# Two blocks' rows of peer_v multiplied on TensorE from a stream of the table, in place of gathered rows

## The chip, the cores and the metric

One core of a Trainium2 chip runs the whole kernel. The metric is the device time of one execution in microseconds; of the kernel before, three runs gave a median of 4606.37 us (4596.55 to 4611.54).

## What is computed

One decoder layer for 512 prompt tokens and 32 sample tokens (8 sequences of 4), width 2048, everything in float32. Two token mixers (attention and a linear recurrence) are merged and projected; then comes the layer that matters here, PEER, a lookup among 16384 experts, and a last RMSNorm. In the reference, for a block of tokens `xt`:

```python
    eid = jnp.take_along_axis(cid, sel, axis=-1).reshape(t, PEER_HEADS * PEER_TOPK)
    gate = jax.nn.softmax(best, axis=-1).reshape(t, PEER_HEADS * PEER_TOPK)
    u = p['peer_u'][eid]
    act = jax.nn.gelu(jnp.einsum('tkd,td->tk', u, xt).astype(F32), approximate=False)
    coef = (gate * act).astype(xt.dtype)
    return jnp.einsum('tk,tkd->td', coef, p['peer_v'][eid])
```

Each token picks 128 experts (8 heads of 16). An expert's number is 128 * i1 + i2, with i1 and i2 found by two searches among 128 keys. For each pick a row of 2048 numbers (8 KB) is taken from `peer_u` and one from `peer_v`; both tables have 16384 rows, 134 MB each. The result is added to the residual `h`, normed and written out.

## The kernel before, in words

All tiles are views of one SBUF area (`area`), and eight PSUM banks (`PS`). Tokens lie in five blocks: prompt blocks 0 to 3 of 128 tokens and block 4 with the 32 sample tokens. Group 0 is blocks 0 and 1, group 1 is blocks 2, 3 and 4. Stages 1 to 8 (projection, recurrence, attention, merge, output projection, norm, expert search) run for group 0, then for group 1; stage 9 runs last, for all. Each stage is a block of five instruction streams (SP for loads and stores, GpSimd, ScalarE, TensorE, VectorE) written out by hand, with semaphores between them; there is no planner, and the order in each stream is the order in the source.

Experts' rows are handled by columns. A column is one pick of all 128 tokens of a block: `fetch_rows` (L213) issues on GpSimd's queue one indirect DMA that gathers 128 rows of 8 KB, one to a partition, into a slot of `ring` (six slots of 2048 words). `use_rows` (L224) takes the columns in the same order on VectorE: a u column is multiplied with the block's normed tokens `Xn` and summed to one number a token (L230); a v column is multiplied with the coefficient and added to the block's sum, which starts from the residual (L236). `use_some(v, n)` takes the next n. `s_row` says that a slot has landed, `s_used` counts the columns used; column c is fetched when column c - 6 is used.

For the 32 sample tokens the 128 picks are spread over four groups of 32 partitions, so block 4 has 32 columns; its four partial sums are added by TensorE with a selection matrix (L1533, L1536).

There are 1088 columns in all, in an order fixed by `U_AT`, `V_AT` and `place` (L196 to L211): u of blocks 0 and 1 (0 to 255), v of 0 and 1 (256 to 511), u of 2, 3, 4 (512 to 799), v of 2, 4, 3. Between u and v of a block, `gelu` (ScalarE, L249) and `coefs` (VectorE, L254) turn the products into coefficients. In stages 1 to 7 of group 1 some columns are used in each step (numbers handed to the stages), beside that group's matmuls. What is left when group 1's expert lists are known is stage 9.

Stage 9 (L1483 to L1583) before: VectorE computes `Xn` of blocks 2 and 3 (L1556), uses the rest of the v columns of blocks 0 and 1, then u of blocks 2 and 3, `Xn` of block 4 (L1562, L1565), `finish(0)`, `finish(1)`, u of block 4, and v of blocks 2, 4 and 3 with the finishes between. `root` (ScalarE, L1500 and L1502) sums the squares of a finished block and takes the root, `finish` (VectorE, L1548 and L1551) norms it, and SP stores it. SP has nothing else to do in stage 9 than to load `final_g` and store five results; TensorE has the sixteen small products of block 4.

## Time and profile before

| | |
|---|---|
| median of three runs | 4606.37 us |
| the profiled execution: time, span | 4601.2 us, 4599.4 us |
| stage 9 (from 2724.4 us) | 1875 us of the span |
| VectorE busy, share of the span | 3156.1 us, 69% |
| GpSimd busy | 2336.2 us, 51% |
| TensorE busy | 2256.9 us, 49% |
| ScalarE busy | 382.4 us, 8% |
| moved by DMA | 1449.84 MB, 1208.03 of them on GpSimd's queue |

The busy shares are means over stages with different limits: stages 1 to 8 have TensorE's matmuls, stage 9 has almost none. PE is TensorE, PEld its weight loads, DVE VectorE, ACT ScalarE, POOL GpSimd; SPq is SP's DMA queue. PEclk and "clock" are the granted clock of TensorE as a share of 2.4 GHz; 0.50 is its lower level, 1.2 GHz. The DMA share is the mean busy share of the core's 16 DMA engines (it can read slightly over 1). A row `A <-B` with a time in brackets says how long the engine stood idle before, and what ended it.

### The profile page before, as it was taken

How to read it: one execution, taken by the hardware profiler on the slowest of the kernel's cores; microseconds unless marked ns; L12 is line 12 of the kernel's file. 1: busy time of each engine (PE TensorE's matmuls, PEld its weight loads, DVE VectorE, ACT ScalarE, POOL GpSimd, SP SyncE). 2: the span in 40 equal slices, each digit the busy share in tenths (PEclk: the TensorE clock that was granted, in tenths of full speed). 3: DMA queues.
4: the chain of work that ended last, by engine and by line, in shares of the span. 5: the costliest groups of instructions: out<-in, count | busy, mean ns of one | idle time of the engine just before them, and what ended most of it. 6: DMA issues, size and time to landing. Idle time of an engine off the chain costs nothing. (4 is left out here: it accounts for less than half of the span.)

```text
span 4599.4 us, 26445 instructions
## 1 busy us (share of the span) xinstructions
PE 2256.9 (49%) x9593; PEld 1661.3 (36%) x9593; DVE 3156.1 (69%) x3880; ACT 382.4 (8%) x791; POOL 2336.2 (51%) x1124
## 2 busy tenths in 40 slices
PE   7989999698578888788886920000000000000000
PEld 6868888676443334566664710000000000000000
DVE  2340002849864445655576799999999999999998
ACT  2420001012221111000001000000000000000000
POOL 0000000035334442544464028888888888888887
PEclk9999999899888888899998955555555555555555
DMA  4334544379768776999898329999999999999999
GB/s 158 126 110 150 161 146 139 129 289 402 280 262 333 323 323 257 364 361 361 326 396 336 117 97 416 422 422 419 422 419 405 422 422 422 420 421 419 415 422 376
DMA packets 386117, 1449.84 MB, mean 315 GB/s; under 512 B 21558, under 2 KB 239319, under 8 KB 240611
## 3 DMA queue, kind: packets, MB, share of 16 engines
q0 software_dynamic: 161280, 1208.03, 63.8%
q1 hardware_dynamic: 223918, 239.76, 15.9%
q8 instruction: 76, 1.25, 0.1%
q10 hardware_dynamic: 788, 0.36, 0.0%
q14 instruction: 55, 0.44, 0.0%
HBM read 1441.23 MB, written 6.83 MB: 315 GB/s over the span
## 5 line engine op out<-in xcount | busy, mean ns | idle before, releaser
L219 POOL DMA_INDIRECT area<-in_peer_u_dram,area x544 | 1113.8, 2047 | 1613.9 <-POOLq L1322 906.5
L219 POOL DMA_INDIRECT area<-in_peer_v_dram,area x544 | 1175.6, 2161 | 552.9 <-DVE area L236 346.0
L236 DVE SCALAR_TENSOR_TENSOR area<-area 128x2048 f32<-128x2048 f32 x544 | 1279.0, 2351 | 84.7 <-DMA area<-in_peer_v_dram,area 14.1
L230 DVE CUSTOM_DVE_ANT_0 area<-area 128x2048 f32<-128x2048 f32 x544 | 1233.4, 2290 | 138.7 <-DMA area<-in_peer_u_dram,area 137.8
L1536 PE MATMUL PS<-area 128*32 128x512 f32 x8 | 6.3, 967 | 1535.9 <-DVE area L236 1535.9
L1536 PEld LDWEIGHTS PS<-area 128*32 128x32 f32 x8 | 1.2, 167 | 1541.6 <-DVE area L236 1537.6
L1121 PE MATMUL PS<-area 128*128 128x256 f32 (+1 forms) x2048 | 485.7, 401 | 37.1 <-DMA area<-in_w_in_dram 32.1
L1121 PEld LDWEIGHTS PS<-area 128*128 128x128 f32 x2048 | 397.9, 195 | 123.2 <-DMA area<-in_w_in_dram 33.9
L1170 DVE TENSOR_TENSOR area<-area,PS 128x256 f32<-128x256 f32 (+1 forms) x32 | 14.0, 438 | 454.2 <-PE PS L1131 454.2
L1206 PE MATMUL PS<-area 128*128 128x256 f32 (+1 forms) x1280 | 283.7, 384 | 31.1 <-DMA area<-in_w_out_dram 27.7
L547 PE MATMUL PS<-area 128*128 128x256 f32 (+1 forms) x1280 | 286.6, 386 | 14.7 <-DMA area<-in_w_in_dram 14.7
L1131 PE MATMUL PS<-area 128*128 128x256 f32 (+1 forms) x1024 | 244.5, 401 | 51.9 <-DMA area<-in_w_lru_up_dram 51.9
L1206 PEld LDWEIGHTS PS<-area 128*128 128x128 f32 (+1 forms) x1280 | 224.9, 177 | 89.9 <-DMA area<-in_w_out_dram 29.6
L547 PEld LDWEIGHTS PS<-area 128*128 128x128 f32 (+1 forms) x1280 | 226.6, 178 | 72.8 <-DMA area<-in_w_in_dram 17.0
L1342 PE MATMUL PS<-area 128*128 128x256 f32 (+1 forms) x1024 | 240.7, 397 | 23.4 <-DVE PS L1381 21.7
L1131 PEld LDWEIGHTS PS<-area 128*128 128x128 f32 x1024 | 199.1, 195 | 95.4 <-DMA area<-in_w_lru_up_dram 53.7
L1342 PEld LDWEIGHTS PS<-area 128*128 128x128 f32 x1024 | 195.8, 192 | 64.6 <-DVE PS L1381 21.8
L536 PE MATMUL PS<-area 128*128 128x256 f32 (+1 forms) x512 | 123.7, 406 | 44.9 <-PEq L1322 35.4
L976 PE MATMUL PS<-area 128*64 128x512 f32 x256 | 142.9, 646 | 0.0
L1012 PE MATMUL PS<-area 128*32 128x512 f32 x256 | 126.9, 656 | 17.1 <-DMA area<-in_cache_v_dram,area 17.1
L536 PEld LDWEIGHTS PS<-area 128*128 128x128 f32 x512 | 100.9, 198 | 67.1 <-issue 36.8
L1226 DVE TENSOR_TENSOR area<-area,PS 128x256 f32<-128x256 f32 (+1 forms) x40 | 16.0, 416 | 148.2 <-PE PS L1206 140.6
(229 smaller groups left out, 1838.0 us busy)
## 6 DMA issues: line engine op xcount, KB each, us to landing
area<-in_w_in_dram SPq DMA_DIRECT2D x56, 2048.0 KB, 8.0
area<-in_w_out_dram SPq DMA_DIRECT2D x16, 2048.0 KB, 8.6
area<-in_peer_wq_dram SPq DMA_DIRECT2D x16, 2048.0 KB, 8.3
area<-in_w_att_up_dram SPq DMA_DIRECT2D x16, 1024.0 KB, 6.2
area<-in_w_lru_up_dram SPq DMA_DIRECT2D x16, 1024.0 KB, 9.0
area<-in_peer_u_dram,area POOLq DMA_INDIRECT x544, 11.5
area<-in_peer_v_dram,area POOLq DMA_INDIRECT x544, 11.4
area<-in_x_prompt_dram SPq DMA_DIRECT2D x8, 1024.0 KB, 7.3
```

Of the source, the lines that this page charges most:

```text
L219: g_.indirect_dma_start(ring[c % RING], None, io[("peer_u", "peer_v")[table]][0], bass.IndirectOffsetOnAxis(ap=slot_col(eid0, eid1, tb, j) ...
L230: v.tensor_tensor_reduce(row, row, Xn[(0, 1, 0, 1, 0)[tb]], 1.0, 0.0, ALU.mult, ALU.add, act).then_inc(s_used, 1)
L236: v.scalar_tensor_tensor(dst, row, act, dst, ALU.mult, ALU.add).then_inc(s_used, 1)
L536: ins = pe.matmul(PS[:, n % 4, 0:n_], W[:, c % 2, d, j * P:(j + 1) * P], xnT[g][:, d, :], start=d == 0, stop=d == DC - 1)
L547: ins = pe.matmul(PS[:rows(tb), 4 + k % 2, 0:HC], xnT[g][:, d, i * P:i * P + rows(tb)], W[:, a, d, :], start=d == 0, stop=d == DC - 1)
L976: pe.matmul(PS[64 * bb:64 * bb + 64, qd, :], qbd[:, 2 * pr + bb, gg, :], KTs[:, U % 4, :], start=gg == 0, stop=gg == 3).then_inc(s_sc, 1)
L1012: ins = pe.matmul(dst, wTs[:, 8 * hf + j, cols], rows_[:, j, :], start=False, stop=hf == 1 and j == 7)
L1121: ins = pe.matmul(PS[:, 4 * part + 2 * (i % 2) + x, 0:n_], W[:, part, d, x * P:(x + 1) * P], xnT[g][:, d, :], start=d == 0, stop=d == DC - 1)
L1131: ins = pe.matmul(PS[:, 4 * part + 2 * (i % 2) + x, 0:n_], up[:, AC * part + d, x * P:(x + 1) * P], src[:, d, :], start=d == 0, stop=d == ...
L1206: ins = pe.matmul(PS[:rows(tb), k % 8, 0:HC], mT[g][:, d, i * P:i * P + rows(tb)], W[:, c % 2, d, :], start=d == 0, stop=d == DC - 1)
L1226: v.tensor_tensor(dst, dst, PS[:rows(tb), k % 8, 0:HC], ALU.add).then_inc(s_hadd, 1)
L1342: ins = pe.matmul(PS[:, 2 * (c % 2) + u, 0:n_], W[:, c % 2, d, u * P:(u + 1) * P], xn2T[g][:, d, :], start=d == 0, stop=d == DC - 1)
```

## The change

The v columns of blocks 1 and 2 are not gathered. The coefficients of these 256 tokens are spread into a matrix over all experts, and TensorE multiplies it with all of `peer_v`, which SP streams in 128 chunks of 128 rows (one chunk for each i1, its partitions are i2; 128 x 8 KB). The column list becomes `SEGS`: u of 0 and 1, 96 v columns of block 0, u of 2, the other 32 of block 0, u of 3, u of 4, v of 4, v of 3; 832 columns. From column 352 on the ring has five slots; the sixth becomes one of three buffers for chunks.

The spread matrix for 64 values of i1 fills two areas (`spread`), so there are two halves, each built and then multiplied. `cut_list` splits the expert numbers into i1 and i2, `turn_lists` and `by_slot` turn them so that the picks lie on the partitions. A batch is four tokens: ScalarE makes a one-hot of i2 (`differences`: the absolute difference to 0..127, four operations of 128 columns; `one_hot`: ReLU of one minus that, 512 columns), VectorE makes a one-hot of i1 with the coefficient in it (`coefficients`: two operations of 4 x 64), TensorE multiplies them (four products 128 x 128 by 64 columns), and ScalarE writes the result from PSUM into `spread` (`keep`: two of 128). `hot2` and `hot1` are two deep, the PSUM result four deep. `products` starts the sums from the residual (first half) or from the first half's sums, and adds eight products of 512 columns for each chunk; a chunk's buffer is loaded again when it is used.

VectorE's order is new: the rest of the first 352 columns; 32 batches with four u columns of block 2 after each; 32 batches with one v column after each second one; v of block 0 to its end; `Xn` of block 4; 96 columns; 64 batches with one column after each; and the rest, with `finish(0)` to `finish(3)` ahead of the last 24 columns. ScalarE takes the sums after each half, and all five roots come at the end. Of the constants only the table of small integers grows, from 16 to 128 columns.

```diff
-N_COLS = 2 * (SEQ + NS)
-RING = 6
+RING, RING2 = 6, 5
+
+SEGS = ((0, 0, 0, 128), (0, 1, 0, 128), (1, 0, 0, 96), (0, 2, 0, 128), (1, 0, 96, 32), (0, 3, 0, 128),
+        (0, 4, 0, 32), (1, 4, 0, 32), (1, 3, 0, 128))
+COLS = [(table, tb, j0 + j) for table, tb, j0, n in SEGS for j in range(n)]
+N_COLS = len(COLS)
+RING_END = 352
...
+        SLOT = [c % RING if c < RING_END else (c - RING_END) % RING2 for c in range(N_COLS)]
+        NTH, LAST = [], []
+        for c in range(N_COLS):
+            earlier = [e for e in range(c) if SLOT[e] == SLOT[c]]
+            NTH.append(len(earlier) + 1)
+            LAST.append(earlier[-1] if earlier else None)
+
+        def end_of(table, tb):
+
+            return max(c for c in range(N_COLS) if COLS[c][:2] == (table, tb)) + 1
...
             for c in range(fetched[0], min(upto, N_COLS)):
-                table, tb, j = place(c)
-                if c >= RING:
-                    g_.wait_ge(s_used, c - RING + 1)
-                g_.indirect_dma_start(ring[c % RING], None, io[("peer_u", "peer_v")[table]][0],
+                table, tb, j = COLS[c]
+                if LAST[c] is not None:
+                    g_.wait_ge(s_used, LAST[c] + 1)
+                g_.indirect_dma_start(ring[SLOT[c]], None, io[("peer_u", "peer_v")[table]][0],
                                       bass.IndirectOffsetOnAxis(ap=slot_col(eid0, eid1, tb, j), axis=0)
-                                      ).then_inc(s_row[c % RING], 16)
+                                      ).then_inc(s_row[SLOT[c]], 16)
                 fetched[0] = c + 1
...
-                    dst = (h0[:, 0], h0[:, 1], h1[:, 0], h1[:, 1], Xn[1])[tb]
+                    dst = (h0[:, 0], None, None, h1[:, 1], Xn[1])[tb]
...
+        DENSE = (1, 2)
+        NH1 = NK // 2
+        spread = [at(o, 32 * 256, "p (i t) -> p i t", i=32) for o in (W_AT, 37280)]
+        lists = at(35648, 3 * 256, "p (a t) -> p a t", a=3)
+        hot2 = at(49568, 2 * 4 * NK, "p (b t n) -> p b t n", b=2, t=4)
+        hot1 = at(50592, 2 * 4 * NH1, "p (b t n) -> p b t n", b=2, t=4)
+        cut = at(49568, 2 * P, "p (a n) -> p a n", a=2).bitcast(U32)
+        cutf = at(49568 + 2 * P, 2 * P, "p (a n) -> p a n", a=2)
+        vrows = [at(o, D) for o in (45472, 47520, RING2 * D)]
+        iota = const[:, C_IOTA:C_IOTA + NK]
...
+            def batches(half, blocks):
+
+                first = 0 if half == 0 and blocks[0] == 0 else 32 if half == 0 else 64
+                return [(first + k, 128 * blocks[0] + 4 * k) for k in range(32 * len(blocks))]
...
+                    def chunk(n):
+                        sp_.dma_start(vrows[n % 3], io["peer_v"][0][NK * n:NK * (n + 1), :]).then_inc(s_vin[n % 3], 16)
+
+                    chunk(0)
+                    chunk(1)
+                    sp_.wait_ge(s_used, RING_END - 4)
+                    chunk(2)
+                    sp_.wait_ge(s_used, end_of(0, 2))
+                    sp_.dma_start(Xn[0][0:NS], io["norm2_g"][0].partition_broadcast(NS)).then_inc(s_g2, 16)
+                    for n in range(3, NK):
+                        sp_.wait_ge(s_chunk, n - 2)
+                        chunk(n)
+                    sp_.wait_ge(s_chunk, NK)
                     sp_.dma_start(fgb, io["final_g"].partition_broadcast(P)).then_inc(s_gf, 16)
...
+                    def differences(k, t):
+                        if k >= 2:
+                            act.wait_ge(s_spread, k - 1)
+                        for i in range(4):
+                            ins = act.activation(hot2[:, k % 2, i, :], iota, ACT.Abs, bias=lists[:, 1, t + i:t + i + 1])
+                        ins.then_inc(s_diff, 1)
+
+                    def one_hot(k):
+                        act.wait_ge(s_diff, k + 1)
+                        act.activation(hot2[:, k % 2], hot2[:, k % 2], ACT.Relu, bias=ones[:, 0:1],
+                                       scale=-1.0).then_inc(s_hot2, 1)
+
+                    def keep(k, t):
+                        act.wait_ge(s_spread, k + 1)
+                        for a in range(2):
+                            ins = act.activation(spread[a][:, :, t:t + 4],
+                                                 PS[:, k % 4, 0:4 * NH1].rearrange("p (t i) -> p i t", t=4)[:, 32 * a:32 * a + 32],
+                                                 ACT.Copy)
+                        ins.then_inc(s_kept, 1)
+
+                    def build(half, blocks):
+                        todo = batches(half, blocks)
+                        differences(*todo[0])
+                        for n, (k, t) in enumerate(todo):
+                            one_hot(k)
+                            if n + 1 < len(todo):
+                                differences(*todo[n + 1])
+                            keep(k, t)
+
+                    def take_sums(half):
+                        act.wait_ge(s_chunk, NH1 * (half + 1))
+                        for b, dst in enumerate((h0[:, 1], h1[:, 0])):
+                            act.activation(dst, PS[:, 4 * b:4 * b + 4, :].rearrange("p a n -> p (a n)"),
+                                           ACT.Copy).then_inc(s_summed, 1)
+
                     act.wait_ge(s_eps, 1)
-                    root(act, 0)
-                    root(act, 1)
-                    for tb in (2, 3, 4):
-                        gelu(act, tb)
-                    root(act, 2)
-                    root(act, 3)
-                    root(act, 4)
+                    act.wait_ge(s_xn, 1)
+                    by_slot(0)
+                    build(0, [0])
+                    gelu(act, 2)
+                    by_slot(1)
+                    build(0, [1])
+                    take_sums(0)
+                    build(1, [0, 1])
+                    gelu(act, 3)
+                    gelu(act, 4)
+                    take_sums(1)
+                    for n in range(5):
+                        root(act, n)
 
...
+                    def build(half, blocks):
+                        for k, t in batches(half, blocks):
+                            pe.wait_ge(s_hot2, k + 1)
+                            pe.wait_ge(s_hot1, k + 1)
+                            if k >= 4:
+                                pe.wait_ge(s_kept, k - 3)
+                            for i in range(4):
+                                ins = pe.matmul(PS[:, k % 4, NH1 * i:NH1 * (i + 1)], hot2[:, k % 2, i, :], hot1[:, k % 2, i, :],
+                                                start=True, stop=True)
+                            ins.then_inc(s_spread, 1)
+
+                    def products(half):
+                        pe.wait_ge(s_kept, 64 * (half + 1))
+                        for b, src in enumerate((h0[:, 1], h1[:, 0])):
+                            for q in range(4):
+                                pe.matmul(PS[:, 4 * b + q, :], ident, src[:, 512 * q:512 * (q + 1)], start=True, stop=False)
+                        for i in range(NH1):
+                            n = NH1 * half + i
+                            pe.wait_ge(s_vin[n % 3], 16 * (n // 3 + 1))
+                            for b in range(2):
+                                for q in range(4):
+                                    ins = pe.matmul(PS[:, 4 * b + q, :], spread[i // 32][:, i % 32, P * b:P * (b + 1)],
+                                                    vrows[n % 3][:, 512 * q:512 * (q + 1)], start=False, stop=i == NH1 - 1)
+                            ins.then_inc(s_chunk, 1)
+
+                    turn_lists(0)
+                    build(0, [0])
+                    turn_lists(1)
+                    build(0, [1])
+                    products(0)
+                    pe.wait_ge(s_summed, 2)
+                    build(1, [0, 1])
+                    products(1)
+                    pe.wait_ge(s_summed, 4)
                     for n in range(4):
                         pe.matmul(PS[0:NS, n, :], ident[0:NS, 0:NS], h1[0:NS, 2, 512 * n:512 * (n + 1)], start=True, stop=False)
-                    pe.wait_ge(s_used, summed(4))
+                    pe.wait_ge(s_used, end_of(1, 4))
                     for n in range(4):
                         ins = pe.matmul(PS[0:NS, n, :], const[:, C_REP:C_REP + NS], Xn[1][:, 512 * n:512 * (n + 1)],
...
+                    def cut_list(b):
+                        experts = (eid0[:, P:2 * P], eid1[:, 0:P])[b].bitcast(U32)
+                        did(v.tensor_scalar(cut[:, 0, :], experts, 7, None, ALU.logical_shift_right))
+                        did(v.tensor_scalar(cut[:, 1, :], experts, NK - 1, None, ALU.bitwise_and))
+                        settle()
+                        v.tensor_copy(cutf, cut).then_inc(s_cut, 1)
+
+                    def coefficients(half, k, t):
+                        if k >= 2:
+                            v.wait_ge(s_spread, k - 1)
+                        at1 = iota[:, NH1 * half:NH1 * (half + 1)].unsqueeze(1).broadcast_to([P, 4, NH1])
+                        did(v.tensor_tensor(hot1[:, k % 2], at1, lists[:, 0, t:t + 4].unsqueeze(2).broadcast_to([P, 4, NH1]),
+                                            ALU.is_equal))
+                        settle()
+                        v.tensor_tensor(hot1[:, k % 2], hot1[:, k % 2],
+                                        lists[:, 2, t:t + 4].unsqueeze(2).broadcast_to([P, 4, NH1]), ALU.mult).then_inc(s_hot1, 1)
...
+                    v.wait_ge(s_g2, 32)
                     for b in range(2):
-                        did(v.scalar_tensor_tensor(Xn[b], h1[:, b, :], rstd[:, 2 + b:3 + b], gfb, ALU.mult, ALU.mult))
-                    settle()
-                    use_rows(v, U_AT[2])
-                    use_rows(v, U_AT[3])
-                    v.wait_ge(s_gf, 16)
+                        ins = v.scalar_tensor_tensor(Xn[b], h1[:, b, :], rstd[:, 2 + b:3 + b], gfb, ALU.mult, ALU.mult)
+                    ins.then_inc(s_xn, 1)
+                    cut_list(0)
+                    v.wait_ge(s_xn, 1)
+                    use_rows(v, RING_END)
+                    v.wait_ge(s_lists, 1)
+                    for k, t in batches(0, [0]):
+                        coefficients(0, k, t)
+                        use_some(v, 4)
+                    coefs(v, 2)
+                    v.wait_ge(s_spread, 32)
+                    cut_list(1)
+                    use_some(v, 2)
+                    v.wait_ge(s_lists, 2)
+                    for k, t in batches(0, [1]):
+                        coefficients(0, k, t)
+                        if k % 2:
+                            use_some(v, 1)
+                    use_rows(v, end_of(1, 0))
+                    v.wait_ge(s_g2, 48)
+                    did(v.scalar_tensor_tensor(Xn[0][0:NS], h1[0:NS, 2, :], rstd[0:NS, 4:5], Xn[0][0:NS], ALU.mult, ALU.mult))
                     settle()
                     for q in range(1, 4):
                         did(v.tensor_copy(Xn[0][NS * q:NS * (q + 1)], Xn[0][0:NS]))
                     settle()
-                    finish(0)
-                    finish(1)
-                    use_rows(v, U_AT[4])
-                    v.wait_ge(s_used, U_AT[4])
+                    use_some(v, 96)
+                    for k, t in batches(1, [0, 1]):
+                        coefficients(1, k, t)
+                        use_some(v, 1)
+                    use_rows(v, end_of(0, 4))
+                    v.wait_ge(s_used, end_of(0, 3))
                     did(v.memset(Xn[1], 0.0))
                     settle()
-                    use_rows(v, V_AT[2])
-                    coefs(v, 2)
-                    use_rows(v, V_AT[4])
                     coefs(v, 3)
                     coefs(v, 4)
-                    use_rows(v, V_AT[3])
-                    finish(2)
-                    use_some(v, 24)
-                    finish(3)
+                    use_rows(v, end_of(1, 4))
+                    use_some(v, 104)
+                    v.wait_ge(s_gf, 16)
+                    for n in range(4):
+                        finish(n)
                     use_rows(v, N_COLS)
                     finish(4)
```

## Rows read from the trace of the kernel before

**Rows 1.** The span in 40 equal slices: busy tenths of an engine in each.
```profile
PE   7989999698578888788886920000000000000000
DMA  4334544379768776999898329999999999999999
```

**Rows 2.** Windows: stretch, its length, busy us (x instructions) by engine, PEclk, DMA share, GB/s.
```profile
2740.00:4580.00 1840.00, 6.33 (x8) 1.24 (x8) 1726.45 (x1038) 13.84 (x18) 1590.48 (x733) 0.50 1.01 419
2900.00:3200.00 300.00, 0.00 (x0) 0.00 (x0) 280.84 (x144) 3.58 (x4) 261.49 (x120) 0.50 1.01 421
```

**Rows 3.** Groups by line and shape, stage 9: xcount, busy us, mean ns, idle before.
```profile
L236 DVE SCALAR_TENSOR_TENSOR area<-area 128x2048 f32<-128x2048 f32 x454 | 1067.5, 2351 | 61.3 <-DMA area<-in_peer_v_dram,area 6.8 <-DVE area L236 0.9
L230 DVE CUSTOM_DVE_ANT_0 area<-area 128x2048 f32<-128x2048 f32 x288 | 659.0, 2292 | 52.3 <-DMA area<-in_peer_u_dram,area 52.0
...
L219 POOL DMA_INDIRECT area<-in_peer_v_dram,area x448 | 975.0, 2176 | 353.2 <-DVE area L236 214.9 <-issue 138.3
L219 POOL DMA_INDIRECT area<-in_peer_u_dram,area x288 | 622.8, 2163 | 104.0 <-issue 87.9 <-DVE area L230 16.1
```

**Rows 4.** Instructions in order, stage 9: start, duration, engine, line, operation.
```profile
3428.72 2.29 DVE L230 CUSTOM_DVE_ANT_0 area<-area 128x2048 f32<-128x2048 f32 x1 [0.18 <-DMA area<-in_peer_u_dram,area]
...
3431.21 2.29 DVE L230 CUSTOM_DVE_ANT_0 area<-area 128x2048 f32<-128x2048 f32 x1 [0.19 <-DMA area<-in_peer_u_dram,area]
...
3478.62 2.29 DVE L230 CUSTOM_DVE_ANT_0 area<-area 128x2048 f32<-128x2048 f32 x1
...
3480.83 2.29 DVE L230 CUSTOM_DVE_ANT_0 area<-area 128x2048 f32<-128x2048 f32 x1
```

**Rows 5.** Instructions in order, start of stage 9.
```profile
2724.40 7.00 PE L1533 MATMUL PS<-area 32*32 32x512 f32 x8 [47.09 <-PEq L1322]
...
2729.09 4.81 DVE L236 SCALAR_TENSOR_TENSOR area<-area 128x2048 f32<-128x2048 f32 x2
...
2731.71 3.01 POOL L219 DMA_INDIRECT area<-in_peer_v_dram,area  x1 [208.25 <-DVE area L236]
```

**Rows 6.** First gather of all and its use, in order; then DMA issues, us to landing.
```profile
906.98 1.07 POOL L219 DMA_INDIRECT area<-in_peer_u_dram,area  x1 [906.53 <-POOLq L1322]
...
912.69 2.29 DVE L230 CUSTOM_DVE_ANT_0 area<-area 128x2048 f32<-128x2048 f32 x1 [6.11 <-DMA area<-in_peer_u_dram,area]
...
area<-in_peer_v_dram,area POOLq DMA_INDIRECT x544, 11.4
```

**Rows 7.** Groups by shape, VectorE: an operation on two tensors of 256 columns.
```profile
L631 DVE TENSOR_TENSOR area<-area 128x256 f32<-128x256 f32 x8 | 3.4, 419 | 0.0
```

**Rows 8.** ScalarE in order: four operations of 128 columns with a column operand.
```profile
2493.46 1.14 ACT L307 ACTIVATE area<-PS,area 128x128 f32<-128x128 f32 x4 [0.80 <-PE PS L338]
```

**Rows 9.** Groups by shape, ScalarE: 512 and 128 columns, and a table load.
```profile
L578 ACT ACT_TABLE_LOAD x16 | 20.5, 1283 | 0.3
...
L895 ACT ACTIVATE area<-PS,area 128x512 f32<-128x512 f32 x16 | 10.8, 684 | 0.8 <-DVE area L854 0.8
...
L905 ACT ACTIVATE area<-PS 128x128 f32<-128x128 f32 x8 | 2.2, 277 | 7.3 <-PE PS L819 7.3
```

**Rows 10.** TensorE in order: at the upper clock level; after a pause, at the lower.
```profile
2609.63 15.79 PE L1342 MATMUL PS<-area 128*128 128x288 f32 x64
...
2674.24 3.07 PE L1352 MATMUL PS<-area 128*128 128x128 f32 x12 [13.05 <-ACT area L1370]
```

**Rows 11.** Windows, stage 5 of group 1: weights wait, TensorE resumes, weights beside gathers.
```profile
2020.00:2030.00 10.00, 0.14 (x1) 0.14 (x1) 0.00 (x0) 0.00 (x0) 0.00 (x0) 0.50 1.02 403
2030.00:2048.00 18.00, 18.00 (x67) 13.92 (x68) 1.76 (x5) 0.00 (x0) 0.00 (x0) 0.90 0.61 194
2048.00:2100.00 52.00, 46.67 (x191) 36.30 (x190) 39.19 (x41) 1.64 (x4) 30.20 (x15) 0.99 1.01 383
```

**Rows 12.** End of stage 9 in order: the sum of squares after the last row.
```profile
4590.11 1.91 ACT L1500 ACTIVATE area<-area 128x2048 f32<-128x2048 f32 x1 [314.20 <-DVE area L236]
```

**Rows 13.** VectorE in order, stage 5 of group 1: gathers while weights stream.
```profile
2000.64 2.29 DVE L230 CUSTOM_DVE_ANT_0 area<-area 128x2048 f32<-128x2048 f32 x1 [0.63 <-DMA area<-in_peer_u_dram,area]
```

More of the change, by code:

```diff
@@ L38 @@
 C_ID, C_CAUSAL, C_NEW, C_COMB, C_CS, C_ISC, C_REP, C_IOTA, C_ONE, C_PAGE, C_SEL, C_TOK = (
-    0, 128, 256, 384, 448, 528, 530, 562, 578, 706, 707, 723)
-C_END = 727
+    0, 128, 256, 384, 448, 528, 530, 562, 690, 818, 819, 835)
+C_END = 839
 def shape_constants():
@@ L201, in build_trunk @@
         fetched, used = [0], [0]
-        def place(c):
-            for tb in range(5):
-                for table, starts in ((0, U_AT), (1, V_AT)):
-                    if starts[tb] <= c < starts[tb] + (P if tb < TB else NS):
-                        return table, tb, c - starts[tb]
+        SLOT = [c % RING if c < RING_END else (c - RING_END) % RING2 for c in range(N_COLS)]
[6 more added lines that the diff above has]
+            return max(c for c in range(N_COLS) if COLS[c][:2] == (table, tb)) + 1
         def slot_col(tile0, tile1, tb, j):
@@ L225, in use_rows @@
             for c in range(used[0], upto):
-                table, tb, j = place(c)
-                row, act = ring[c % RING], slot_col(acts0, acts1, tb, j)
-                v.wait_ge(s_row[c % RING], 16 * (c // RING + 1))
+                table, tb, j = COLS[c]
+                row, act = ring[SLOT[c]], slot_col(acts0, acts1, tb, j)
+                v.wait_ge(s_row[SLOT[c]], 16 * NTH[c])
                 if table == 0:
```

38 lines of the change are left out of this document (26 added, 12 removed).

## The prediction, made before the change was run

> **What bounds the kernel now.** Read the 40 slices first: after slice 24 TensorE has no work and the DMA share is 9 to the end [rows 1]. This tail (2724 us to the end, 1875 us) is where the change lies. The windows say that in it VectorE is busy for 1726 of 1840 us and the 16 DMA engines are full: share 1.01 at 419 to 421 GB/s [rows 2]. One gathered column is 128 rows of 8 KB, 1.049 MB, so 1.049/421 = 2.49 us of DMA; 733 columns in 1840 us give 2.51 us with the hiccups. The groups of instructions show how near VectorE is: 2.35 us for a row of v (454 of them), 2.29 for a row of u (288), and 736 gathers issued by GpSimd [rows 3]. Which of the two is last is read from the instructions in order: in steady state each u row waits 0.18 us for its transfer and they start 2.485 us apart, while right after a pause, with rows in hand, they start 2.21 us apart [rows 4]. So for u the DMA is the bound, by 0.27 us a column; for v, at about 2.46 us of VectorE, the two are level. VectorE's 94% is mostly a copy of the DMA's rate.
>
> **What the change takes away and adds.** Unchanged up to 2724 us: the first 352 columns are the same, in the same slots; 1088 - 742 = 346 of them are used by then. Removed are the v columns of blocks 1 and 2: 256 gathers, 256 VectorE rows. Left in the tail are 486 rows to use, 832 - 352 = 480 to fetch. Added are 128 chunks of peer_v, each again 128 rows of 8 KB, which I price like a column (2.49 us): 608 transfers in place of 736, so the DMA floor falls from 1833 to 1514 us, by 319. From this come off the stretches in which the DMA now can't be kept full. In order:
>
> *Start.* Xn of blocks 2 and 3 until 2729.1 as before [rows 5], then the list is cut (three short VectorE operations, at most 0.42 us each by [rows 7], about 1 us), then six rows in hand (14.7 us). Ring slots are freed differently: the first fetch waits for the third row, about 2737.4 instead of 2731.7, and a transfer on idle queues lands 5.7 us after its issue (906.98 to 912.69) [rows 6], plus up to 3 us with VectorE busy. First new row used at about 2748.
>
> *First build (block 1, lower half): 32 batches, each with 4 u rows.* VectorE per batch: two 256-element operations at 0.42 us [rows 7] and gaps, 0.9, plus 4 x 2.21 = 9.74 us. DMA: 4 x 2.49 = 9.96. ScalarE and TensorE (below, under 3 us) are covered by this. 32 x 9.96 = 319 us. The ring falls from 6 to 5: a slot now has 12.4 us for landing (5.7, some 8 with busy VectorE) and use (2.3), so 5 suffice; were the 11.4 us between issue and landing today [rows 6] not mere queueing, a column would take (11.4 + 2.3)/5 = 2.74 and this stage 32 us more. I take nothing, since that landing time is a full queue's. End 3067. GELU, second list, two rows: 12 us. 3079.
>
> *Second build (block 2, lower half): 32 batches, one v row per two batches.* Now the batch itself is the pace. ScalarE: four 128-column operations 1.14 us [rows 8], one of 512 at 0.68, two from PSUM of 128 at 0.28 with overlap 0.5 [rows 9]; 2.3 us, and up to three waits on other engines. TensorE's four weight loads and small products take 4 x 0.256 = 1.0 us at the lower clock level [rows 10] and lie beside ScalarE's differences of the next batch. I take 2.9 us: 93 us, in which only 16 columns (40 us) are fetched. Bounds: 2.3 (all hops hidden) and 5.9 (nothing overlaps: 0.9 + 0.7 + 1.0 + 0.5 + 1.1 + half a row + hops). End 3172.
>
> *First products: 64 chunks beside 110 rows* (14, then 96). TensorE per chunk: 8 products of 512 columns at 15.79/(64 x 288) = 0.857 ns [rows 10] = 3.5 us at 2.4 GHz; at the 1.2 GHz that the whole tail has now, the eight 512-column products at its start took 7.0 [rows 5]. DMA: 3 chunks and 5 rows are in hand, 3 chunks are loaded ahead for the next half: (64 + 105) x 2.49 = 421 us. TensorE 64 x 3.5 = 225, or 450 at the low level; VectorE 110 x 2.4 = 264. The DMA is last; with starting products 425 us. The clock matters little here: 18 us of unbroken work after 10 us with next to none were granted 0.90 [rows 11]. End 3597.
>
> *Third build (both, upper half): 64 batches, one row each.* VectorE 0.9 + 2.35 = 3.25 is now past ScalarE's 2.9 and the DMA's 2.49: 3.3 x 64 = 211 us; bounds 2.9 and 6.9 (nothing overlaps). The sums taken from PSUM (two of 2048 columns, 1.9 us each [rows 12]) are over before VectorE arrives. End 3808.
>
> *Second products: 64 chunks beside 136 rows, finishes, 24 rows.* DMA (61 + 131) x 2.49 = 478; zeroing and coefficients 4; four finishes 10 (2.35 us each and a reciprocal), in which the ring only fills; 24 rows at 2.46, 59; from the end of the last row to the end 9.3 as now (4590.1 to 4599.4) [rows 12]. End 4368.
>
> So the span goes from 4599.4 to 4368, -231: 319 saved, less 53 in the second build (93 - 40) and 52 in the third (211 - 159); the 17 left over are mostly hiccups of today's tail that I don't carry over (736 x 0.02 = 15). The execution profiled took 4601.2 (span + 1.8), the median of the runs is 4606.4, 0.11% above: forecast **4375 us**, own range 4325 to 4430.
>
> A rule on the batches: the Trainium skill, page "ScalarE: Activation LUTs", section "Table sets: the hidden batching unit", says that cheap functions (relu, copy, abs) are in every set. By it no table is loaded within a batch. The trace bears out copies only; no absolute value or ReLU runs in it.
>
> **Rivals.**
>
> *Gathers crowd the chunks out.* Where weights streamed beside gathers, a u row waited 0.63 us for its transfer instead of 0.19 [rows 13], so they came 2.9 us apart instead of 2.49: the gathers kept 85% of the engines, and TensorE waited for weights. For: two queues on the same engines there too. Against: those weights came in 1 KB rows, a chunk has 8 KB rows like a gather; at equal shares the chunks finish first and nothing is lost. Price: 110 rows take 110 x 2.9 = 319 us, in which 319/2.49 - 110 = 18 chunks come; with 3 in hand 43 are left, alone at TensorE's 3.5 us: 470 instead of 425; likewise 517 instead of 478. +84: 4460. Wholly one after the other: +125, 4500. Only if TensorE also stayed at 7 us a chunk would it be slower than before, against which [rows 11] speak.
>
> *Both streams together get less.* With weights and gathers mixed the engines moved 383 GB/s at share 1.01 [rows 11]. On the 899 us of transfers in the product stages that is 421/383: +89, 4465. Against: small packets there. The Trainium skill, page "DMA: Bandwidth & Descriptors", section "Where 436 GB/s comes from", holds that loads from HBM are bound near 358 GB/s per core; the tail's 421 GB/s contradict it for gathers, and no run here shows it for the mixture. By it this rival would be 4533.
>
> *Tables are reloaded in every batch.* A load is 1.28 us, and the LRU stage pays one at each change of function, 16 of each [rows 9]. Two a batch: 2.9 becomes 5.5 in the second build (+83) and 3.3 becomes 5.5 in the third (+141), hidden in the first: 4600, no change. Copies after other functions ran without one, which speaks against it.
>
> *Slower: the batch is a round trip.* Place: second and third build. Each operand is only two deep and passes ScalarE, VectorE, TensorE and ScalarE again; if each step waits for the last, 5.9 and 6.9 us a batch: +96 and +230, 4700, and the DMA is left a fifth to a third used there. It decides from 5.3 and 5.7 us a batch (231/96 = 2.4 above mine). Against: VectorE needs only the batch before last to be done, PSUM has four banks, and ScalarE works one batch ahead.
>
> That the change doesn't remove what it says can't be: the gathers are counted out in the column list.
>
> **How the numbers follow.** Forecast 0.56; crowding out 0.16; less together 0.10; tables 0.05; round trip 0.08; below 4310 0.05 (builds at 2.3 us, chunks faster than columns). The range reaches from 4310 to 4530: it takes in the forecast, crowding out and most of the third case, 0.8. Faster by over 0.3% (14 us, what a measurement here can tell from none): 0.86; within 0.3%: 0.05; slower: 0.09.
>
> **What would show it.** Columns 832 and chunks 128; DMA share near 1.0 in the first build and both products, some 0.5 and 0.8 in the second and third build; batches at 10.0, 2.9 and 3.3 us; clock near 1.0 in the products; u rows some 5 us apart while chunks come; two stretches of products of some 320 us each, VectorE still gathering when they end. Wrong would be: TensorE still multiplying when VectorE stands at its coefficients (crowding), table loads in the builds, batches past 5.3 us, under 400 GB/s at full share.

## The result and the profile after

The changed kernel takes 4405.65 us (median of 4 runs, 4402.3 to 4418.41) against 4603.57 for four runs of the kernel before: a ratio of 0.9579 [0.9564, 0.9593], so 4.2% faster. The forecast was 4375, 31 us too low; the range 4310 to 4530 holds the time. The profiled execution took 4408.91 us, its span is 4406.9.

The 40 slices of the kernel after (of before: [rows 1]): TensorE's share, its granted clock, and the DMA share.

```profile
PE   7979998969668888878887692111699996699990
PEclk9989999989888888989998896555599995599995
DMA  5334444459958777899989831999599998999999
```

The zeros that filled TensorE's row from slice 25 to the end are gone but for the last slice. Two stretches of products at full clock stand out, slices 30 to 33 and 36 to 39, each behind a build at half clock (slices 26 to 29, and 34 and 35). From slice 26 the DMA share falls below 9 in slice 29, the second build, and in slice 34, in the third.

The windows of the same kernel, one for each stage (stretch, length, busy us and instructions by engine, granted clock, DMA share, GB/s; of before [rows 2]): first build, second build, first products, third build, second products, the rest.

```profile
2746.80:3078.30 331.50, 62.08 (x256) 57.00 (x256) 312.42 (x319) 69.11 (x216) 285.21 (x130) 0.50 1.00 405
3084.40:3184.40 100.00, 63.05 (x256) 57.06 (x256) 66.24 (x83) 68.10 (x216) 18.91 (x19) 0.50 0.55 199
3184.40:3632.80 448.40, 448.37 (x1040) 198.17 (x1040) 262.22 (x217) 0.00 (x0) 123.72 (x112) 1.00 0.99 412
3640.40:3837.10 196.70, 124.19 (x506) 112.34 (x505) 191.47 (x249) 138.72 (x440) 61.05 (x62) 0.50 0.94 328
3837.10:4285.10 448.00, 447.99 (x1040) 198.06 (x1040) 282.02 (x122) 0.24 (x2) 127.27 (x119) 1.00 1.00 417
4285.10:4406.90 121.80, 10.51 (x16) 2.00 (x16) 106.76 (x51) 16.25 (x18) 78.65 (x37) 0.55 0.92 377
```

Read the third line first: TensorE is busy for 448.37 of 448.40 us at clock 1.00, and the DMA share is 0.99. Two resources are full at once, and the forecast had only one of them full.

Against the forecast, stage by stage (us; the marks of the forecast are those in its own steps):

| stage | forecast | measured | off by |
|---|---|---|---|
| to the first new row | 2748 | 2746.8 | -1 |
| first build | 319 | 331.5 | +12.5 |
| between first and second build | 12 | 6.1 | -6 |
| second build | 93 | 100.0 | +7 |
| first products, to VectorE going on | 425 | 456.0 | +31 |
| third build (measured: 62 of its 64 batches) | 211 | 196.7 | -14 |
| second products and the rest | 560 | 569.8 | +10 |
| end of the span | 4368 | 4406.9 | +39 |

Part of the total is luck: the steps were 60 us too short and 21 us too long, and the two set each other off.

The largest item is one wait. VectorE in the kernel after, at the coefficients of the third build's third batch, then TensorE in order ahead of it, and ScalarE right behind TensorE (start, duration, engine, line, operation, [idle before, and what ended it]):

```profile
3640.45 0.43 DVE L1687 TENSOR_TENSOR area<-area 128x256 f32<-128x256 f32 x1 [38.48 <-PE PS L1637]
```
```profile
3184.41 8.90 PE L1645 MATMUL PS<-area 128*128 128x512 f32 x16 [0.54 <-ACT area L1587]
...
3193.15 439.63 PE L1651 MATMUL PS<-area 128*128 128x512 f32 x1024
```
```profile
3632.82 3.65 ACT L1604 ACTIVATE area<-PS 128x2048 f32<-128x2048 f32 x2 [448.46 <-PE PS L1651]
```

VectorE has used its 110 rows, and the first two batches' coefficients and rows of the third build, and stands for 38.5 us. For 31 of them TensorE is not yet through with 439.6 us of unbroken products; in the last 7.6 ScalarE takes the sums (3.65 us) and the third build's first batch passes ScalarE and TensorE. 1024 instructions stand there for 512 products of the source (64 chunks of 8): each float32 product is two instructions, 0.429 us each, so a chunk costs TensorE 6.87 us and not 3.5. The groups of the tail say the same, and show what is left of VectorE's work (of before: [rows 3]):

```profile
L1651 PE MATMUL PS<-area 128*128 128x512 f32 x2048 | 879.3, 592 | 0.0
...
L238 DVE CUSTOM_DVE_ANT_0 area<-area 128x2048 f32<-128x2048 f32 x288 | 656.4, 2289 | 166.5 <-DMA area<-in_peer_u_dram,area 165.5
L244 DVE SCALAR_TENSOR_TENSOR area<-area 128x2048 f32<-128x2048 f32 x198 | 465.4, 2350 | 180.5 <-DMA area<-in_peer_v_dram,area 172.9
```

TensorE never waited for a chunk (idle before L1651: 0.0). VectorE has 256 rows of v fewer, the rows cost the same each (2.35 and 2.29 us), and its idle time ahead of rows is 347 us where it was 114: the rows come further apart because chunks come between them.

### The profile page after: what moved, and what is told of

Same layout as the page of the kernel before. It is cut to its first block and busy times, and to the rows that moved or that the text cites. A ratio compares the mean times of both kernels' runs of the same rounds, so it can differ in the third digit from the quotient of the medians.

```text
span 4406.9 us, 33325 instructions
## 1 busy us (share of the span) xinstructions
PE 3401.8 (77%) x12703; PEld 2285.6 (52%) x12703; DVE 2648.8 (60%) x3886; ACT 673.2 (15%) x1696; POOL 1446.1 (33%) x868
## 3 DMA queue, kind: packets, MB, share of 16 engines
HBM read 1307.33 MB, written 6.83 MB: 298 GB/s over the span
## 5 line engine op out<-in xcount | busy, mean ns | idle before, releaser
L227 POOL DMA_INDIRECT area<-in_peer_u_dram,area x544 | 936.2, 1721 | 2220.1 <-DVE area L238 981.1
L1651 PE MATMUL PS<-area 128*128 128x512 f32 x2048 | 879.3, 592 | 0.0
L244 DVE SCALAR_TENSOR_TENSOR area<-area 128x2048 f32<-128x2048 f32 x288 | 676.8, 2350 | 203.3 <-DMA area<-in_peer_v_dram,area 179.6
L227 POOL DMA_INDIRECT area<-in_peer_v_dram,area x288 | 462.5, 1606 | 649.4 <-DVE area L244 548.0
L1651 PEld LDWEIGHTS PS<-area 128*128 128x128 f32 x2048 | 389.1, 190 | 489.8 <-issue 489.8
L1637 PE MATMUL PS<-area 128*128 128x64 f32 x1024 | 251.2, 427 | 394.3 <-issue 245.6
L1129 PEld LDWEIGHTS PS<-area 128*128 128x128 f32 x2048 | 396.9, 194 | 123.9 <-DMA area<-in_w_in_dram 33.8
L1637 PEld LDWEIGHTS PS<-area 128*128 128x128 f32 x1024 | 228.2, 328 | 418.5 <-issue 293.4
L1178 DVE TENSOR_TENSOR area<-area,PS 128x256 f32<-128x256 f32 (+1 forms) x32 | 14.0, 437 | 457.1 <-PE PS L1139 457.1
L1139 PEld LDWEIGHTS PS<-area 128*128 128x128 f32 x1024 | 199.7, 196 | 98.0 <-DMA area<-in_w_lru_up_dram 55.2
L1350 PEld LDWEIGHTS PS<-area 128*128 128x128 f32 x1024 | 194.5, 191 | 64.5 <-DVE PS L1389 21.8
L1576 ACT ACTIVATE area<-area 128x128 f32<-128x128 f32 x512 | 162.5, 395 | 0.1
```

Of the source, the lines that this page charges most:

```text
L227: g_.indirect_dma_start(ring[SLOT[c]], None, io[("peer_u", "peer_v")[table]][0], bass.IndirectOffsetOnAxis(ap=slot_col(eid0, eid1, tb, j), ...
L244: v.scalar_tensor_tensor(dst, row, act, dst, ALU.mult, ALU.add).then_inc(s_used, 1)
L1129: ins = pe.matmul(PS[:, 4 * part + 2 * (i % 2) + x, 0:n_], W[:, part, d, x * P:(x + 1) * P], xnT[g][:, d, :], start=d == 0, stop=d == DC - 1)
L1139: ins = pe.matmul(PS[:, 4 * part + 2 * (i % 2) + x, 0:n_], up[:, AC * part + d, x * P:(x + 1) * P], src[:, d, :], start=d == 0, stop=d == ...
L1350: ins = pe.matmul(PS[:, 2 * (c % 2) + u, 0:n_], W[:, c % 2, d, u * P:(u + 1) * P], xn2T[g][:, d, :], start=d == 0, stop=d == DC - 1)
L1576: ins = act.activation(hot2[:, k % 2, i, :], iota, ACT.Abs, bias=lists[:, 1, t + i:t + i + 1])
```

## The experiments

The theory after reading this profile: the mechanism is the one forecast (fewer transfers in a tail bound by the DMA), and the 31 us of the first products are TensorE's, from two instructions a product. Rivals: the two streams hold each other up on the DMA's engines; or the gain is not the DMA's but VectorE's. Every ratio below is to runs of the kernel before that were timed with that experiment (medians from 4598.06 to 4605.43 us); medians of two experiments were not all timed together, so a few us between them say little, and the lengths of the stages say more.

**Half the products.** TensorE's work for the chunks of each half, but for the last chunk, is cut to half the columns; the stream stays whole.

```diff
-                                for q in range(4):
+                                for q in range(2 if i < NH1 - 1 else 4):
```

> Of each chunk but the last of a half, only two of the four column groups are multiplied (half of the sums is left out); loads, rows and order are as in the changed kernel (span 4406.9 us, first products 448 us, third build from 3640 us). Theory (a chunk costs TensorE 6.9 us, sixteen instructions of 0.43, not 3.5; TensorE sets the first products, the DMA the second): the first products become bound by the DMA, VectorE no longer waits 38 us before the third build, which starts near 3605; the last stretch (570 us from the second products' start) stays. Span 4372, 35 less. Rival (the DMA sets both product stages, chunks crowded by gathers): nothing moves, 4400 to 4410.

Measured: 4376.4 us, 0.9524 [0.9502, 0.9547]; the span 4366.6. TensorE in order, and the window from the start of the products to VectorE's coefficients:

```profile
3192.07 3.70 PE L1651 MATMUL PS<-area 128*128 128x512 f32 x8 [1.14 <-DMA area<-in_peer_v_dram]
3197.00 3.70 PE L1651 MATMUL PS<-area 128*128 128x512 f32 x8 [1.23 <-DMA area<-in_peer_v_dram]
```
```profile
3172.00:3597.00 425.00, 249.37 (x536) 97.73 (x535) 255.04 (x208) 6.69 (x11) 157.88 (x109) 0.88 1.01 422
```

Now TensorE waits 1.2 us for each chunk. Chunks come some 4.95 us apart, about twice 2.49: the stream and the gathers share the engines evenly and together move 422 GB/s. TensorE is through with its chunks at 3498, VectorE goes on at 3597.7 without a wait, and the stage takes 426 us (from 3171.6), the forecast's 425. That is the stage with a chunk near TensorE's forecast price (3.70 us); what the forecast lacked was the price. The second products and the rest take 569 us here, from 3797.5 to 4366.6, as in the changed kernel (569.8): there TensorE was not the last.

**Three chunks only.** The other side: the stream is taken away, and TensorE multiplies the first three chunks over and over.

```diff
-                    for n in range(3, NK):
-                        sp_.wait_ge(s_chunk, n - 2)
-                        chunk(n)
...
-                            pe.wait_ge(s_vin[n % 3], 16 * (n // 3 + 1))
+                            pe.wait_ge(s_vin[n % 3], 16)
```

> Only chunks 0 to 2 are loaded, and all 128 multiplications use them (the sums are of other rows of peer_v); TensorE's work and the gathers are as in the changed kernel. 125 MB of loads are gone. Theory (TensorE sets the first products): they still take 448 us and the third build still starts near 3640; the stretch from the second products' start to the end is no longer DMA bound: 448 of products, then sums, finishes, 24 rows and the end, 535 in place of 570. Span 4373. Rival (the DMA sets the first products): they shrink to the rows' own 110 x 2.49 = 274 us, and the span falls to 4200 or less.

Measured: 4373.25 us, 0.9505 [0.9486, 0.9524]; span 4373.0. The window of the first products, and VectorE's wait at their end:

```profile
3181.00:3629.00 448.00, 448.00 (x1040) 197.89 (x1038) 261.14 (x217) 0.00 (x0) 243.38 (x112) 1.00 0.64 265
```
```profile
3637.02 0.42 DVE L1684 TENSOR_TENSOR area<-area 128x256 f32<-128x256 f32 x1 [173.90 <-PE PS L1634]
```

With the DMA at 0.64 the stage is as long as before, and VectorE waits 173.9 us instead of 38.5. So beside TensorE's products the whole stream costs 32 us by the medians, none of it in this stage, and TensorE alone sets the first products.

**Six slots.** The first build, +12.5 us: the ring of five, which the forecast priced at nothing and bounded by 32. Here the sixth slot stays with the ring until column 480.

```diff
-RING_END = 352
+RING_END = 480
...
-                    sp_.wait_ge(s_used, RING_END - 4)
-                    chunk(2)
                     sp_.wait_ge(s_used, end_of(0, 2))
+                    chunk(2)
...
-                    use_rows(v, RING_END)
+                    use_rows(v, 352)
```

> The ring keeps six slots until column 480, so through the first build; the third chunk buffer is taken from it only then. Measured in the changed kernel: 331.5 us for the first build, 10.4 us a batch of four rows, where 9.96 was forecast from the DMA alone. Theory (with five slots a row's landing and use no longer cover VectorE's pause for the coefficients): 9.96 us a batch, first build 319, span 4394. Rival (the pauses themselves, or chunk loads, cost it): no change, 4407.

Measured: 4394.68 us, 0.9554 [0.9536, 0.9572]. The third and the fourth row of the first batch in the changed kernel, and in this one:

```profile
2751.54 2.29 DVE L238 CUSTOM_DVE_ANT_0 area<-area 128x2048 f32<-128x2048 f32 x1 [0.17 <-DMA area<-in_peer_u_dram,area]
...
2754.79 2.29 DVE L238 CUSTOM_DVE_ANT_0 area<-area 128x2048 f32<-128x2048 f32 x1 [0.95 <-DMA area<-in_peer_u_dram,area]
```
```profile
2758.40 2.28 DVE L238 CUSTOM_DVE_ANT_0 area<-area 128x2048 f32<-128x2048 f32 x1
...
2760.61 2.28 DVE L238 CUSTOM_DVE_ANT_0 area<-area 128x2048 f32<-128x2048 f32 x1
```

And this kernel's window of the first build:

```profile
2754.00:3070.00 316.00, 62.10 (x256) 57.02 (x256) 309.58 (x319) 69.40 (x217) 276.31 (x129) 0.50 1.01 420
```

With six slots these two rows stand 2.21 us apart with no wait, over the build VectorE waits 4.9 us for its 128 rows instead of 17.0, the engines move 420 GB/s instead of 405, and the build takes 316 us instead of 331.5. The DMA share hardly tells the two apart (1.01 and 1.00): a ring that is too small shows in the GB/s. In the changed kernel the loss lies mostly at the start of the build; its first and its last third:

```profile
2746.80:2860.00 113.20, 21.34 (x88) 19.59 (x88) 102.95 (x104) 24.32 (x77) 97.06 (x44) 0.50 1.00 393
2960.00:3078.30 118.30, 21.48 (x89) 19.60 (x88) 114.05 (x118) 24.89 (x76) 101.61 (x48) 0.50 1.01 414
```

The rivals fall: the pauses for the coefficients are in both kernels, and in the changed kernel no chunk is loaded during this build. So five slots in place of six cost 15.5 us of the stage. Of this, 4.9 us are a later start: the first gather goes out 7.8 us before the first new row is used (2739.03 to 2746.84), with six slots 12.7 us (2741.24 to 2753.97). By the median the whole kernel gains 11.0, but the two ratios' intervals overlap, and the stages before the change's part ended about 7 us later in this profile; the stage is the evidence here.

**The one-hot ahead.** The second build, +7 us. ScalarE, TensorE and ScalarE in the changed kernel, one batch:

```profile
3093.95 0.72 ACT L1581 ACTIVATE area<-area 128x512 f32<-128x512 f32 x1
...
3094.73 1.97 PE L1637 MATMUL PS<-area 128*128 128x64 f32 x8 [1.14 <-ACT area L1581]
...
3096.74 0.45 ACT L1587 ACTIVATE area<-PS 128x128 f32<-128x128 f32 x2 [0.90 <-PE PS L1637]
3097.07 0.72 ACT L1581 ACTIVATE area<-area 128x512 f32<-128x512 f32 x1
```

It is a ring: `one_hot` 0.72, TensorE 1.97, `keep` 0.45, and `one_hot` again 3.12 us later, because `keep` of this batch stands ahead of `one_hot` of the next in ScalarE's order. The experiment turns these two round.

```diff
+                        one_hot(todo[0][0])
                         for n, (k, t) in enumerate(todo):
-                            one_hot(k)
                             if n + 1 < len(todo):
                                 differences(*todo[n + 1])
+                                one_hot(todo[n + 1][0])
                             keep(k, t)
```

> ScalarE computes the one-hot of the next batch before it keeps the result of this one; in the changed kernel it does so after. Measured there: 3.11 us a batch in the second and third build, of which TensorE's eight instructions take 1.97, then keeping 0.45 and the one-hot 0.72, in a ring. Theory (this ring is the pace of the second build; VectorE's 0.9 + 2.2 us sets the third just as much): 2.5 us a batch in the second build, 20 us less in all, third build unchanged; span 4387. Rival (TensorE or VectorE alone is the pace): no change in either, 4407. Rival (the ring is the pace of both): 2.5 in both, 60 less.

Measured: 4372.91 us, 0.95 [0.9481, 0.9519], a gain of 33 us by the medians. TensorE's batches in the second build are now 2.24 us apart:

```profile
3129.64 1.97 PE L1638 MATMUL PS<-area 128*128 128x64 f32 x8 [0.28 <-ACT area L1581]
3131.89 1.97 PE L1638 MATMUL PS<-area 128*128 128x64 f32 x8 [0.27 <-ACT area L1581]
```

The second build takes 73 us instead of 100, at the pace of ScalarE, which is now busy for 63.05 of the 64.00 us from 3090. The theory had 2.5 us a batch there and the third build unchanged, the second rival 2.5 in both; neither came out. The third build goes from 196.7 to 186.9: there VectorE's own 0.45 + 0.35 + 2.21 = 3.01 us a batch (two coefficient operations and a row, start to start) becomes the pace, which is why the same edit gives 27 us in one build and 10 in the other.

**Both**, the six slots and the one-hot ahead:

> Six slots through the first build and the one-hot computed ahead, together. Theory (the two act in different stages, both ahead of stages whose length TensorE or the DMA sets, so nothing is given back): first build 317 us instead of 331, second 73 instead of 100, third 187 instead of 197; span 15 + 36 less, 4356. Rival (the first products, now begun earlier, end when the DMA has brought the 110 rows, so part is given back): 4371 or more.

Measured: 4358.64 us, 0.947 [0.9455, 0.9485]. The two gains, 11 and 33, add up to 44; 47 were measured. The span is 4358.1 where 4356 was expected, so nothing is given back.

**Rows moved to where VectorE would stand.** What is left is VectorE's wait beside the first products and rows that come after the last product. To the kernel with both, more rows are moved ahead: one after every batch of the second build, 120 instead of 96 beside the first products, the GELU and coefficients of blocks 3 and 4 within the third build, and 12 rows instead of 24 after the finishes. The core of it:

```diff
                         coefficients(0, k, t)
-                        if k % 2:
-                            use_some(v, 1)
-                    use_rows(v, end_of(1, 0))
+                        use_some(v, 1)
...
-                    use_some(v, 96)
+                    use_some(v, 120)
...
+                        if k == 64 + 40:
+                            v.wait_ge(s_used, end_of(0, 3))
+                            did(v.memset(Xn[1], 0.0))
+                            settle()
+                            coefs(v, 3)
+                            coefs(v, 4)
...
+                    use_rows(v, N_COLS - 12)
```

> As the run before, and rows moved ahead: one v or u row after every batch of the second build (32 instead of 16), 120 rows beside the first products (634 of the columns used then instead of 608), the third build with 62 rows, with the coefficients of blocks 3 and 4 computed inside it so that v rows can follow; 12 rows instead of 24 left behind the finishes. Theory (VectorE and the DMA stand idle in the first products because TensorE sets them, 38 us in the changed kernel, and the DMA sets the end): second build 104, first products 456 as before, third build 199, second products and the rest 503 instead of 571; span 4331. Rival (the DMA sets the first products as forecast): they get longer by 14 rows, 35 us, and the span stays at 4356.

Measured: 4335.57 us, 0.9417 [0.9401, 0.9433], 1.6% less than the change as made; the span is 4334.3 where 4331 was expected. Both stretches of products:

```profile
3178.00:3618.00 440.00, 439.99 (x1026) 194.88 (x1024) 265.45 (x232) 0.00 (x0) 118.86 (x117) 1.00 1.01 420
3833.00:4273.00 440.00, 440.00 (x1026) 194.94 (x1024) 273.91 (x118) 0.00 (x0) 122.55 (x117) 1.00 1.01 422
```

TensorE and the DMA are both full throughout; nothing is left to move between these two within the products.

**One block only.** The test of the mechanism itself: block 2's v rows are gathered again, and only block 1 is multiplied from the stream. That takes away 128 gathers and adds 128 chunks, so the DMA moves what it moved before, while VectorE has 128 rows less to use.

```diff
-SEGS = ((0, 0, 0, 128), (0, 1, 0, 128), (1, 0, 0, 96), (0, 2, 0, 128), (1, 0, 96, 32), (0, 3, 0, 128),
+SEGS = ((0, 0, 0, 128), (0, 1, 0, 128), (1, 0, 0, 96), (0, 2, 0, 128), (1, 0, 96, 32), (1, 2, 0, 128), (0, 3, 0, 128),
...
-        DENSE = (1, 2)
+        DENSE = (1,)
```

> Only block 1 goes over TensorE; the v rows of block 2 are gathered again (column list of 960). The stream of 128 chunks stays, TensorE has half the products, and both builds have four rows to each batch. Theory (the gain is what the DMA moves less: each block taken over saves 128 transfers, and the stream costs 128 whatever their number): the tail has 608 gathers and 128 chunks, 736 transfers as before the change, and the DMA share is 1.0 throughout; span 4600 to 4630 (five slots make a build of 32 batches some 12 us slower), no gain at all. Rival (the gain is VectorE's, which loses 128 of its 742 rows in the tail, some 300 us, half of what the change takes): about half the change's gain, 4500.

Measured: 4615.16 us, 1.003 [1.0014, 1.0046]: nothing is gained, as expected. Its tail in one window:

```profile
2740.00:4590.00 1850.00, 629.90 (x1568) 309.32 (x1568) 1463.23 (x1038) 154.91 (x458) 1177.81 (x606) 0.67 1.01 416
```

VectorE is busy for 1463 us in this window where it was 1726 in a nearly equal one [rows 2], and it gains nothing by it: the DMA is full at 416 GB/s. A rival in which VectorE's relief is the gain is refuted. The stream of the table is paid for by the first block; the second block is the one that gains, 4615.16 - 4405.65 = 210 us.

## Why the prediction was right, and where its sum was not

*The mechanism.* Right. The gain comes from 128 transfers less in a tail that the DMA bounds. The one-block kernel shows it from both sides: against the kernel before it has as many transfers and 128 rows less on VectorE, and gains nothing; against it the change has 128 transfers less, and gains 210 us. What the builds give back is as the forecast had it in kind: DMA shares of 0.55 and 0.94 in the second and third build (forecast 0.5 and 0.8).

*A chunk on TensorE, the step that failed.* "8 products of 512 columns ... = 3.5 us at 2.4 GHz" counted products of the source where the rows that gave the 0.857 ns count instructions [rows 10]. The hint stood in the prediction's own rows: the x8 of [rows 5] are a loop over four products, and not "the eight 512-column products". The chunk's price is 6.87 us, the first products are TensorE's at 8.9 + 439.6 = 448.5 us, and not the DMA's at 421. With that one number the forecast's steps give a span of 4368 + (448.5 - 425) = 4391.5, and about 4398 for the median. That the prediction names 450 us for the low clock level is a coincidence: the clock was 1.00. The sums and the first batch behind the products, "over before VectorE arrives" in the forecast, came after it had arrived and cost the 7.6 us from 3632.8 to 3640.45. In the second products the slip cost nothing: TensorE's 448 us lie inside the 491 until 4327.9, and with half the products this stretch was no shorter. The Trainium skill, page "FP8 and Floating Point Precision", section "TensorE Precision Notes", says that true FP32 takes four passes through the PE array; by that a chunk is estimated at 8 x 512 x 4 / 2.4 GHz = 6.83 us. The trace agrees, with 6.87.

*The ring of five.* "I take nothing" was wrong by 15.5 us, inside the bound of 32 given for it. The sum behind it was (8 + 2.3)/5 = 2.06 us a column. Measured, a slot's round in the first build is on average 5 x 2.59 = 12.95 us: 9.0 until the gather has landed (median of this stretch), 2.3 of use, and 1.6 left over, which I take to be time in which a row has landed and VectorE is not there yet, or a slot is free and GpSimd has not issued for it; the sum did not have these. With six slots the landing takes 11.2 us at a higher rate, so part of the landing time is indeed queueing. The average hides a course: in the first third a gather landed in 7.4 us (median) at 393 GB/s, in the last in 9.0 at 414. Late in the build five slots came close to the DMA's pace, as forecast; why they fell short before is not shown by any run.

*The second build.* 3.11 us a batch against 2.9. Inside the 2.9, TensorE's part was taken as 1.0 us (the same slip, 8 instructions and 1.97 us) and as lying beside ScalarE; it lies in series with it. The one-hot ahead takes it off the ring: 2.24.

*The third build.* 3.11 against 3.3. VectorE's part of it is 3.01, below the 3.25 I had summed, since a u row costs 2.21 and not 2.35. Some 6 of the 14 us are the two batches that VectorE had done before its wait. In the changed kernel the ring of 3.11 is last by 0.1 us, and VectorE's gap of 0.10 after each row is that.

*The rest, +10.* From 3837.1 to 4327.9 the DMA engines moved 204.8 MB, 195.3 transfers of 1.049 MB, where the forecast had 192: 3.3 x 2.49 = 8 us. One of them is the final norm's gain, left out of the sum (the list of DMA issues of the changed kernel; KB, median us to landing):

```profile
area<-in_final_g_dram SPq DMA_DIRECT2D x1, 1024.0 KB, 8.9
```

The other 2.3 I take to be rows already under way for the stretch behind the finishes: 135 gathers were issued here and not 131. No run tests that. Another us is the end, 10.2 us after the last row instead of 9.3.

*The rivals.* Gathers crowd the chunks out: refuted. TensorE never waited for a chunk, and where it could wait (half the products) chunks and gathers came at equal rates. Both streams together get less: refuted, 412 to 422 GB/s. The Trainium skill, page "DMA: Bandwidth & Descriptors", section "Where 436 GB/s comes from", bounds loads from HBM near 358 GB/s a core; with both streams at work this case's 412 to 422 GB/s lie about a sixth above it, and the measurement decides. Tables reloaded in every batch: refuted, by the tail's only two loads on ScalarE in the kernel after:

```profile
L1581 ACT ACTIVATE area<-area 128x512 f32<-128x512 f32 x128 | 92.4, 722 | 0.1
...
L260 ACT ACT_TABLE_LOAD x1 | 1.3, 1283 | 0.0
L1532 ACT ACT_TABLE_LOAD x1 | 1.3, 1283 | 0.0
```

The Trainium skill's page "ScalarE: Activation LUTs", section "Table sets: the hidden batching unit", puts absolute value and ReLU into every set, and the trace agrees: 128 batches without a load. The round trip, the rival that would have been slower: half of it is there, the ring over ScalarE and TensorE, but it is 3.11 us long and not 5.9, far from the 5.3 from which it would have decided.

*The signs that would have shown it wrong.* One of the prediction's signs was met, and meant something else: TensorE was still multiplying when VectorE stood at its coefficients. It had been put down to crowding. TensorE's own waits for chunks (none) tell the two apart. "Two stretches of products of some 320 us each" were 448 us each, by the price of a chunk.

## What to carry to other kernels

Take the count of instructions from the trace and not from the source when a duration is multiplied: here one float32 product is two. Where a tail is bound by transfers, count transfers: the stream of the whole table costs the same for any number of blocks, so the first block only paid for it, and the second gained 210 us of the 319 that its 128 gathers had taken (128 x 2.49). The rest went where the builds keep the DMA idle and where the products last longer on TensorE than on the DMA. This does not go on: a third block, which was not run, would add an estimated 128 x 8 x 0.429 = 439 us to products in which TensorE is already full, more than the 319 it would take from the DMA. Then look for stages in which another engine is last, turn round what stands in a ring there, keep a slot for as long as it is free, and move rows into them: together that was worth a further 1.6%.

## What the runs showed of the hardware that I had not expected

- A float32 product of 512 columns is two instructions of 0.429 us at granted clock 1.00.
- A stream of 8 KB rows and gathers of 8 KB rows share the DMA engines evenly in the kernel with half the products (59.2 and 59.5 MB between 3200 and 3480): some 4.95 us from chunk to chunk, about twice the 2.49 of one transfer, where weights in 1 KB rows had left the gathers 85% [rows 13].
- In the builds TensorE runs 1.97 us out of 3.11 and was granted the lower of its levels (0.50) all through; with the one-hot ahead it runs 1.97 us out of 2.24, and it was still 0.50 (3090 to 3154). In the kernel with half the products it runs 3.70 us and waits 1.2, and between 3200 and 3480 it was granted 0.99.
